# Keys turned by VectorE and DMA instead of TensorE, scores two halves later, and a new order on VectorE

### What does this kernel compute?

```python
u = rms_norm(h, g_mix)
z = u @ w_in                                   # (256, 1024) @ (1024, 3088)
gq, gk, gv, gg, ga, mq, mk, mv = split(z)
log_a = log_sigmoid(ga @ w_gla_a2 + b_gla_a) / 16
o_gla = gla_chunked(heads(gq), heads(gk), heads(gv), heads(log_a))   # 4 heads, chunks of 64
o_gla = rms_norm(o_gla, g_gla_out) * silu(gg)
q = rope(rms_norm(heads(mq), g_moba_q), positions)                   # 4 heads of 128
k = rope(rms_norm(heads(mk), g_moba_k), positions)
o_moba = moba_attention(q, k, heads(mv))       # 256 tokens: causal softmax attention
h = h + concat(o_gla, o_moba) @ w_out
...                                            # MLP of 4096, output gate
```

### Which lines change?

Four things: the rotated, normalised keys are transposed in 32x32 squares by VectorE and sent through HBM (`k_via`), and TensorE's eight transposes and ScalarE's copy of them fall away; the scores of each pair of heads stand two halves later in TensorE's program, and the transposed-A products of the linear attention two halves later as well; both round trips (keys and GLA operands) are put behind half 21's load, ahead of the rest of the weights, with the load of `g_ple` behind them; and VectorE's order is changed: the reduction of the queries' squares moves behind the GLA transposes, the trigonometric arguments are worked out earlier, and the transpose of the probabilities moves from before the states to behind them.

```diff
-Q_TURN, GLA_TURN, PROBS_TURN = 17, 22, 30
+Q_TURN, K_TURN, GLA_TURN, PROBS_TURN = 17, 21, 21, 30
...
-        squares = work[:, 0:T * NW]
+        squares_q = g_ple_b[:, :]
+        squares_k = work[:, 0:T * NW]
...
-        k_T = qk_T[:, HEADS * SEQ:].rearrange("p (h s) -> p h s", h=HEADS)
+        k_landed = qk_T[:, HEADS * SEQ:]
+        k_T = k_landed.rearrange("p (i h t f) -> p h t i f", i=4, h=HEADS, t=T)
...
+        k_squares = gla_T[:, :, :].rearrange("p b s -> p (b s)").rearrange("p (j b f) -> p j b f", j=4, b=8)
+        k_via = nc.dram_tensor("k_via", (4, SQ, 4, 8 * SQ), F32, kind="Internal").ap()
...
# SyncE
                 if i == 5:
-                    nc.sync.dma_start(g_ple_b[:, :], g_ple.partition_broadcast(P)).then_inc(ple_in, 16)
                     load(H_PP, cols_half(w_pp, 0, NW))
...
+                    if v == K_TURN:
+                        sp.wait_ge(k_squared, 1)
+                        turn_out(k_squares, k_via, k_out)
+                        sp.wait_ge(k_out, 16 * 4)
+                        nc.sync.dma_start(k_landed, k_via.rearrange("j q i x -> (j q) (i x)")).then_inc(k_in, 16)
                     if v == GLA_TURN:
                         sp.wait_ge(gla_squared, 2)
                         turn_out(gla_squares, gla_via, gla_out)
                         sp.wait_ge(gla_out, 16 * 4)
                         nc.sync.dma_start(gla_landed, gla_via.rearrange("j q i x -> (j q) (i x)")).then_inc(gla_in, 16)
+                        sp.wait_ge(msq_ready, 2)
+                        nc.sync.dma_start(g_ple_b[:, :], g_ple.partition_broadcast(P)).then_inc(ple_in, 16)
...
# ScalarE
-            act.wait_ge(msq_ready, 1)
-            rough_rsqrt(rs_q[:, :], ss_q[:, :], rough_qk, HD)
             group_out(1)
...
-            act.wait_ge(kT_done, 1)
-            nc.scalar.activation(k_T.rearrange("p (a h) s -> p a (h s)", a=2), ps[:, 6:8, :], ACT.Copy).then_inc(kT_copied, 1)
             split(17)
             split(18)
+            act.wait_ge(msq_ready, 2)
+            rough_rsqrt(rs_q[:, :], ss_q[:, :], rough_qk, HD)
             split(19)
...
# VectorE
             split(8)
-            mean_square(0, ss_q)
...
             split(14)
+            dve.wait_ge(qk_ready, 6)
+            nc.vector.transpose(k_squares.rearrange("p j (h t) f -> p t h j f", t=T),
+                                z[:, Z_MK, :, :].rearrange("p t (h j f) -> p t h j f", h=HEADS, j=4)).then_inc(k_squared, 1)
             split(15)
+            split(16)
...
-            split(16)
+            mean_square(0, squares_q, ss_q)
             split(17)
+            split(18)
+            dve.wait_ge(rough_qk, 2)
             link(nc.vector.tensor_scalar(ss_q[:, :], ss_q[:, :], 1.0 / HD, EPS, ALU.mult, ALU.add))
-            dve.wait_ge(rough_qk, 1)
             link(refine(rs_q[:, :], ss_q[:, :], nq[:, :]))
...
-            split(18)
             split(19)
...
             split(22)
-            dve.wait_ge(probs_ready, 2)
-            nc.vector.transpose(probs_squares.rearrange("p j b f -> p b j f"),
-                                probs.rearrange("p h (m j f) -> p (h m) j f", m=3, j=4)).then_inc(probs_squared, 1)
...
             last.then_inc(states_ready, 1)
+            dve.wait_ge(probs_ready, 2)
+            nc.vector.transpose(probs_squares.rearrange("p j b f -> p b j f"),
+                                probs.rearrange("p h (m j f) -> p (h m) j f", m=3, j=4)).then_inc(probs_squared, 1)
             split(23)
             split(24)
             split(25)
...
# TensorE
-            for v in (10, 11, 12, 13):
+            for v in (10, 11, 12, 13, 14, 15):
                 w_in_half(v)
...
+            w_in_half(16)
+            w_in_half(17)
             pe.wait_ge(decays_ready, 3)
             pe.wait_ge(gains_ready, 2)
-            pe.wait_ge(qk_ready, 6)
-            for hd in range(HEADS):
-                for t in range(T):
-                    c = ((hd % 2) * T + t) * P
-                    mm = nc.tensor.transpose(ps[:, 6 + hd // 2, c:c + P], z[:, Z_MK, t, hd * HD:(hd + 1) * HD], ident[:, :])
-            mm.then_inc(kT_done, 1)
-            for v in (14, 15):
-                w_in_half(v)
...
             pe.wait_ge(q_side_by_side, 1)
-            pe.wait_ge(kT_copied, 1)
+            pe.wait_ge(k_in, 16)
             scores(0)
             scores(1)
-            w_in_half(16)
+            w_in_half(18)
             scores(2)
             scores(3)
-            w_in_half(17)
+            w_in_half(19)
...
             # the transposed-A products of the linear attention
-            w_in_half(18)
-            w_in_half(19)
```

More of the change, by code:

```diff
@@ L244, in build @@
         q_squared, q_out, q_in, q_side_by_side = sem("q_squared"), sem("q_out"), sem("q_in"), sem("q_side_by_side")
-        kT_done, kT_copied = sem("kT_done"), sem("kT_copied")
+        k_squared, k_out, k_in = sem("k_squared"), sem("k_out"), sem("k_in")
         gla_ops, gla_squared, gla_out, gla_in, gla_side_by_side = (
@@ L314, in _ @@
             load_x(1)
+            nc.sync.dma_start(inv_b[:, :], inv_freq.partition_broadcast(P)).then_inc(inv_in, 16)
             for j in range(2, 4):
@@ L317, in _ @@
             load(H_GROUP[1], cols_half(w_in, 0, GROUP_COLS[1]))
-            nc.sync.dma_start(inv_b[:, :], inv_freq.partition_broadcast(P)).then_inc(inv_in, 16)
             for j in range(1, 4):
@@ L454, in _ @@
             split(4)
-            act.wait_ge(consts, 1)
-            nc.scalar.activation(triangles[:, 0, :], tri[:, :], ACT.Copy).then_inc(triangles_ready, 1)
-            nc.scalar.activation(triangles[:, 1, :], rest[:, :], ACT.Copy).then_inc(triangles_ready, 1)
             act.wait_ge(ga_done, 1)
@@ L467, in _ @@
             split(6)
+            act.wait_ge(consts, 1)
+            nc.scalar.activation(triangles[:, 0, :], tri[:, :], ACT.Copy).then_inc(triangles_ready, 1)
+            nc.scalar.activation(triangles[:, 1, :], rest[:, :], ACT.Copy).then_inc(triangles_ready, 1)
             act.wait_ge(neg_abs_ready, 1)
@@ L477, in _ @@
             act.wait_ge(z_ready, 1)
-            nc.scalar.activation(squares, z[:, Z_MQ, :, :].rearrange("p t n -> p (t n)"), ACT.Square).then_inc(sq_ready, 1)
+            nc.scalar.activation(squares_q, z[:, Z_MQ, :, :].rearrange("p t n -> p (t n)"), ACT.Square).then_inc(sq_ready, 1)
             split(9)
@@ L486, in _ @@
             nc.scalar.activation(decay[:, :, :, :].rearrange("p a t c -> p (a t c)"), ps[:, 4, 0:8], ACT.Exp).then_inc(decays_ready, 1)
-            act.wait_ge(msq_ready, 1)
-            rough_rsqrt(rs_q[:, :], ss_q[:, :], rough_qk, HD)
             group_out(1)
             act.wait_ge(z_ready, 2)
-            act.wait_ge(msq_ready, 1)
-            nc.scalar.activation(squares, z[:, Z_MK, :, :].rearrange("p t n -> p (t n)"), ACT.Square).then_inc(sq_ready, 1)
+            nc.scalar.activation(squares_k, z[:, Z_MK, :, :].rearrange("p t n -> p (t n)"), ACT.Square).then_inc(sq_ready, 1)
             split(12)
             split(13)
-            act.wait_ge(msq_ready, 2)
+            act.wait_ge(msq_ready, 1)
             rough_rsqrt(rs_k[:, :], ss_k[:, :], rough_qk, HD)
@@ L707, in _ @@
             split(1)
-            low_transposed(0, 2)
-            split(2)
-            low_transposed(0, 3)
-            dve.wait_ge(ga_hi_ready, 1)
-            nc.vector.tensor_tensor(ga_pack[:, :, LOWRANK:2 * LOWRANK], w_ga[:, :, :], ga_pack[:, :, 0:LOWRANK].bitcast(F32),
-                                    ALU.subtract).then_inc(ga_lo_ready, 1)
-            split(3)
             dve.wait_ge(inv_in, 16)
@@ L721, in _ @@
             link(nc.vector.tensor_scalar(turns[:, :], turns[:, :], -ROUND, None, ALU.add))
+            low_transposed(0, 2)
+            split(2)
             for part in (PI_A, PI_B, PI_C):
                 link(nc.vector.scalar_tensor_tensor(angle[:, :], turns[:, :], -part, angle[:, :], ALU.mult, ALU.add))
+            low_transposed(0, 3)
+            dve.wait_ge(ga_hi_ready, 1)
+            nc.vector.tensor_tensor(ga_pack[:, :, LOWRANK:2 * LOWRANK], w_ga[:, :, :], ga_pack[:, :, 0:LOWRANK].bitcast(F32),
+                                    ALU.subtract).then_inc(ga_lo_ready, 1)
+            split(3)
             link(nc.vector.tensor_scalar(angle[:, :], angle[:, :], PI_BELOW, -PI_BELOW, ALU.min, ALU.max))
@@ L748, in _, with mean_square @@
             nc.vector.tensor_tensor(la_lo[:, :, :], la[:, :, :], la_hi[:, :, :].bitcast(F32), ALU.subtract).then_inc(la_lo_ready, 1)
-            def mean_square(i, ssd):
+            def mean_square(i, squares, ssd):
                 dve.wait_ge(sq_ready, i + 1)
@@ L780, in _ @@
             split(11)
-            mean_square(1, ss_k)
+            mean_square(1, squares_k, ss_k)
             split(12)
@@ L784, in _ @@
             split(13)
-            dve.wait_ge(rough_qk, 2)
+            dve.wait_ge(rough_qk, 1)
             link(nc.vector.tensor_scalar(ss_k[:, :], ss_k[:, :], 1.0 / HD, EPS, ALU.mult, ALU.add))
@@ L1243, in _ @@
```

(26 more changed lines are left out.)

### Where does the old version spend its time?

One profiled execution on the slowest core, in us unless ns is written; L12 is line 12 of the kernel. 1 busy time (PEld: TensorE's weight loads), 2 busy tenths in 40 slices (PEclk: granted clock), 3 DMA queues, 4 the chain that ended last, 5 costly groups with the idle time before them and its releaser, 6 DMA issues.

```text
span 326.4 us, 4302 instructions
## 1 busy us (share of the span) xinstructions
PE 321.3 (98%) x1660; PEld 268.5 (82%) x1660; DVE 227.1 (70%) x328; ACT 183.8 (56%) x260; POOL 21.7 (7%) x33
## 2 busy tenths in 40 slices
PE   8999999999999999999999999999999999999995
PEld 4887888887878889888888888888888888888884
DVE  4688899988965679867565575475655754846863
ACT  3796875599465548653554455445434453635842
POOL 4005450003400000000000000000000000000000
PEclk9999999999999999999999999999999999999999
DMA  7988769594755453575555546556555555560002
GB/s 214 386 303 302 214 181 321 165 387 149 245 208 173 132 193 130 196 240 192 196 187 188 200 151 219 189 182 197 191 190 193 186 199 188 181 199 9 0 34 96
DMA packets 28408, 62.88 MB, mean 193 GB/s; under 512 B 2346, under 2 KB 4964, under 8 KB 28388
## 3 DMA queue, kind: packets, MB, share of 16 engines
q1 hardware_dynamic: 28368, 62.60, 57.1%
q10 hardware_dynamic: 20, 0.01, 0.0%
HBM read 59.72 MB, written 2.88 MB: 192 GB/s over the span
## 4 chain that ended last, share of the span: by engine, by line
PE 93%; DVE 4%; DMA 1%; ACT 0%; issue 0%; SPq 0%
PE ps L1368 18%; PE ps L1100 18%; PE ps L1101 17%; PE ps L1104 17%; PE ps L1371 9%; PE ps L1124 3%; PE ps L1131 2%; DVE w_lo L649 1%; DMA z<-in_w_ple_proj 1%; PE ps L1433 1%; PE ps L1434 1%; PE ps L1432 1%; PE ps L1152 1%; PE ps L1388 1%; PE ps L1147 1%; PE ps L1261 1%
## 5 line engine op out<-in xcount | busy, mean ns | idle before, releaser
L988 DVE TENSOR_TENSOR w_lo<-w_raw,w_hi 128x1024 fp32r<-128x1024 f32 x56 | 68.4, 1224 | 56.0 <-ACT w_hi L603 55.8
L603 ACT ACTIVATE w_hi<-w_raw 128x1024 fp32r<-128x1024 f32 x56 | 59.3, 1060 | 74.3 <-PE ps L1371 40.2
L1368 PE MATMUL ps<-act_hl,w_hi 128*128 128x512 f32 x248 | 77.8, 395 | 0.0
L649 DVE TENSOR_TENSOR w_lo<-w_raw,w_hi 128x1024 fp32r<-128x1024 f32 x48 | 60.7, 1281 | 15.2 <-ACT w_hi L383 14.9
L383 ACT ACTIVATE w_hi<-w_raw 128x1024 fp32r<-128x1024 f32 x48 | 50.4, 1058 | 29.6 <-PE ps L1104 29.5
L1100 PE MATMUL ps<-w_hi,mix_hi 128*128 128x512 f32 x160 | 62.5, 391 | 0.0
L1101 PE MATMUL ps<-w_lo,mix_hi 128*128 128x512 f32 x160 | 62.3, 389 | 0.0
L1371 PEld LDWEIGHTS ps<-act_hl,w_lo 128*128 128x128 f32 x248 | 46.6, 188 | 10.9
L1104 PE MATMUL ps<-w_hi,mix_lo 128*128 128x512 f32 x160 | 49.9, 389 | 0.0
L1371 PE MATMUL ps<-act_hl,w_lo 128*128 128x256 f32 x248 | 48.7, 278 | 0.0
L1368 PEld LDWEIGHTS ps<-act_hl,w_hi 128*128 128x128 f32 x248 | 38.2, 189 | 0.5
(11 more groups left out here) (232 smaller groups left out, 333.2 us busy)
## 6 DMA issues: line engine op xcount, KB each, us to landing
w_raw<-in_w_up SPq DMA_DIRECT2D x32, 512.0 KB, 4.1
w_raw<-in_w_down SPq DMA_DIRECT2D x32, 512.0 KB, 4.3
w_raw<-in_w_in SPq DMA_DIRECT2D x20, 512.0 KB, 5.1
w_raw<-in_w_out SPq DMA_DIRECT2D x8, 512.0 KB, 6.8
w_raw<-in_w_ple_gate SPq DMA_DIRECT2D x8, 512.0 KB, 4.0
w_raw<-in_w_in SPq DMA_DIRECT2D x4, 528.0 KB, 9.1
h<-in_x SPq DMA_DIRECT2D x2, 512.0 KB, 7.8
probs_via<-z SPq DMA_DIRECT2D x4, 192.0 KB, 3.5
```

Source lines behind the costliest of these rows:

```text
L603: nc.scalar.activation(halfmat(w_hi, v, 2), raw_half(v), ACT.Copy).then_inc(hi_done, 1)
L649: nc.vector.tensor_tensor(halfmat(w_lo, v, 2), raw_half(v), halfmat(w_hi, v, 2).bitcast(F32), ALU.subtract).then_inc(lo_done, 1)
L988: nc.vector.tensor_tensor(halfmat(w_lo, v, 2), raw_half(v), halfmat(w_hi, v, 2).bitcast(F32), ALU.subtract).then_inc(lo_done, 1)
L1368: nc.tensor.matmul(ps[:, bank + nt, :], wh[:, k, u], act_hl[:, 2 * j + k, :, :], start=j == 0 and k == 0, stop=False, skip_group_check=True)
```

### What were the times without the change?

| | |
|---|---|
| time, median of 3 runs | 328.64 us (328.29 to 329.14) |
| the profiled execution's own time, its span | 328.13 us, 326.4 us |
| TensorE matmul busy | 321.3 us, 98% |
| VectorE busy | 227.1 us, 70% |
| ScalarE busy | 183.8 us, 56% |
| share of the chain that ended last | PE 93%, VectorE 4%, DMA 1% |
| TensorE's granted clock | full in each slice |
| stage 40 to 60 us: TensorE, VectorE, ScalarE | 20.00, 19.76, 13.80 us busy of 20 |
| stage 60 to 80 us | 20.00, 17.97, 15.89 us |
| stage 80 to 100 us | 19.95, 15.92, 11.70 us |

### What was expected?

TensorE, issuing almost without a gap from 20 to 105 us, was taken as the bound. Output transposes: 80.2 + (92.00 - 80.55) + 1.77 = 93.4 us against 92.00 us, at worst +1.4 us; predicted 329.7 us, range 328.2 to 331.0 us.

### Faster or slower?

Change in run time: +0.4%.

| | before | after |
|---|---|---|
| median (lowest to highest) | 328.67 us (327.63 to 330.26), 20 runs | 329.84 us (328.88 to 331.49), 20 runs |
| ratio | | 1.004, 95% interval 1.0028 to 1.0052 |
| profiled execution, its span | 328.13 us, 326.4 us | 329.30 us, 327.6 us |
| TensorE matmul busy | 321.3 us | 319.6 us |
| VectorE busy | 227.1 us | 229.1 us |

What follows compares the result with a forecast made beforehand.

Steps and rivals of the forecast that it cites:

- Removing TensorE's eight key transposes: On TensorE: the keys' eight transposes go away, 1.03 us as counted, about 0.9 us net of overlap with the next matmul.
- The round trip that replaces them: Keys through HBM: back in SBUF at about 61 us, in time for scores starting near 66 us.
- The first masking moves to 66.8 us: On VectorE: with the scores two halves later, the first masking starts near 66.8 us instead of 64.59 us.
- the evacuation of group 4: On ScalarE: about 2 us later than 76.72 us; state matmuls ready near 78.1 us, data near 79, losing most of 0.9 us.
- the state copy: First state copy on VectorE: stays near 80.2 us instead of 80.55 us; 79.7 us if it can come early.
- The output transposes start at 93.4 us: On TensorE: 93.4 us against 92.00 us, at worst +1.4 us; +0.9 us with an early state copy; nothing regained later.
- the 5.05 us that the sum kept: Three splits on VectorE between the first state copy and the output transposes, taken as 5.05 us.
- the probabilities' transpose of 1.77 us: On VectorE: moved from before the state copy, with 0.84 us idle behind it, into the chain after it, adding 1.77 us.
- The way to the other side: Rival: VectorE keeps pace, TensorE waits for neither, 0.9 us stay gained: 327.7 us; chance of faster by over 0.3%: 0.15.
- The 1.2 us reduction: Rival's ground: VectorE is freed of a 1.2 us reduction early and less slowed beside GpSimd.

### Why was the prediction right?

The main cause of the loss: the first masking of the scores on VectorE starts 2.35 us later (66.94 against 64.59 us), and from it to TensorE's output transposes VectorE has 24.71 us of work in both kernels with too little idle time (2.65 us of 27.36 us before) to take that up. 1.17 us are absorbed, and 1.18 us arrive at TensorE, which has nothing later to make them up with. It starts late because the scores are two halves later on TensorE; that alone, in the kernel before, cost 2.25 us (330.84 against 328.59 us measured beside it; it still had the key transposes on TensorE).

VectorE itself would be late too: with the scores of the changed kernel put one half earlier it no longer waits for them, and still comes to the masking 1.68 us later than before. The key transpose is 1.09 us of this: added to the kernel before, it moved the masking by that much, and the kernel took 328.69 us, as before, for the idle time took it up. The rest, about 0.6 us, is the rest of the new order, in it the reduction of the queries' squares (1.18 us, now ahead of the masking; no run put it back alone). So moving the scores is only part of a cure.

Counted from TensorE's small chunk-sum products near 38 us, the masking starts at 29.06 us and the output transposes at 55.30 us in the changed kernel (329.84 us); with the scores one half earlier at 28.35 and 54.62 us (329.35 us), with the key transpose left out at 29.07 and 55.29 us (329.43 us; by the ratio to the kernel before it is as slow as the change, 1.0036 against 1.004), with both at 27.23 and 53.52 us (328.06 us). Of the last gain of 1.78 us, 1.04 us is three subtractions of VectorE behind the first state copy that took 3.69 us and not 4.73 us, because GpSimd was out of their way; so the pair proves two conditions at the masking, and not that the masking alone sets the end.

Point by point, the forecast of 329.7 us (measured 329.84 us):

- Removing TensorE's eight key transposes frees about 0.9 us. Right: the next half starts at 55.21 us instead of 56.05 us, and its second matmul at 55.44 us instead of 56.37 us, 0.93 us. The round trip that replaces them is in time: its load was issued at 58.97 us and took 3.3 us, so the keys were back at 62.3 us and not at 61 us, and TensorE takes them at 66.09 us with no wait.
- The first masking moves to 66.8 us, the evacuation of group 4 follows late, and TensorE loses most of the 0.9 us waiting for it at the state matmuls. Right: 66.94 us, a wait of 0.70 us, and the state copy at 80.34 us where 80.2 us was forecast. But the evacuation was forecast about 2 us later, and it came 1.19 us later, at 77.91 us against 76.72 us.
- The output transposes start at 93.4 us, or at 92.9 us if the state copy comes early, and nothing gives the time back after. Right in size: 93.18 us, and 234.4 us from there to the end in both kernels. Behind the state copy the way grew by 1.39 us and not by 1.77 us, as the three subtractions took 4.73 us and not the 5.05 us that the sum kept.
- The reason given for it was that the probabilities' transpose of 1.77 us was put behind the state copy. This step failed, though the sum stood. With the transpose put back in front the kernel took 329.62 us and the output transposes did not move (55.28 against 55.30 us, counted from TensorE's chunk-sum products). The 0.84 us of idle time that stood between the transpose and the state copy before are not there any more when the masking starts late: with the transpose in front, the state copy follows it with no idle time and comes 1.6 us later. So the transpose costs the same on either side, and the size came out for that reason and not for the one given. What the forecast booked under this transpose is the late start of the masking, carried through a full program.
- The way to the other side was that VectorE would keep pace and the 0.9 us would stay gained. It did not come, and its grounds did not hold. The 1.2 us reduction was not taken off VectorE but moved from 35.93 us to 60.52 us, still ahead of the masking. Where it had stood nothing was freed: from the subtraction in front of it to the rope it was 3.73 us before and 3.71 us after, since VectorE then waited 0.42 us for ScalarE, and a subtraction took 1.82 us beside GpSimd. The size lay near, though: with the scores one half earlier and the key transpose left out (scores then from untransposed keys) the kernel took 328.06 us, 0.18% under before.

The Trainium skill, Perfetto Trace Analysis, section Optimization Strategy, says that a kernel may have several regimes with another most-contended engine in each. The trace of the changed kernel agrees: over the span TensorE's matmuls are busy 98% and VectorE 70%, in these 26 us TensorE 92% and VectorE 94%.

### What carries over to other kernels?

Moving work off the engine with the highest busy share pays only if the engine that takes it has idle time in the same stretch and ahead of the same deadline; read that from the windows of the stretch, not from the page's shares. When one instruction starts at the later of two conditions of nearly equal length, taking one away gives nothing and taking the other away gives only the difference, and the pair tells what the start is worth: edit both before either is dismissed. Then read the rows between that start and the end as well, since part of the gain can come by another way, here 1.04 of 1.78 us by GpSimd. And in a program that runs without idle time, changing the order of two pieces moves the wait and not the end.

### What did the runs show of the hardware?

The same low-part subtraction on VectorE (128x1024, both inputs in SBUF) took 1.21 to 1.23 us alone and longer beside GpSimd's elementwise work: the one in front of the rope took 1.82 us in the changed kernel while GpSimd ran from 34.28 to 36.56 us, and two of them took 3.45 us, against 2.32 to 2.36 us elsewhere, beside GpSimd's rope products of the keys in both kernels. An instruction with one tensor input did not feel it: the 128x1024 reduction took 1.21 us in the kernel before while GpSimd worked beside it, and the probabilities' transpose took 1.77 us both in the changed kernel, inside GpSimd's 80.17 to 86.17 us, and in the kernel before from 77.93 us, where GpSimd began only at 79.01 us. So the order on VectorE is not quite neutral. In the changed kernel the reduction went out from beside GpSimd's first pair and a subtraction came in, which took 0.6 us longer there. VectorE's and GpSimd's timelines of before, then of after:

```profile
35.93 1.21 DVE L753 TENSOR_REDUCE ss_q<-work 128x8 f32<-128x1024 f32 x1
...
34.87 2.29 POOL L1074 TENSOR_TENSOR scratch<-z,rope 128x512 f32<-128x512 f32 x1
```

```profile
35.82 1.82 DVE L656 TENSOR_TENSOR w_lo<-w_raw,w_hi 128x1024 fp32r<-128x1024 f32 x1 [0.42 <-ACT w_hi L393]
...
34.28 2.28 POOL L1084 TENSOR_TENSOR scratch<-z,rope 128x512 f32<-128x512 f32 x1
```

In the run with the scores one half earlier and no key transpose GpSimd was done at 83.94 us and the three subtractions behind the transpose took 3.69 us, against 4.73 us in the changed kernel, where GpSimd worked on until 86.17 us; that, less 0.3 us by which its state copy came later than expected, is why this run beat its expectation at the output transposes: 53.52 us against 92.1 - 37.88 = 54.2 us after the chunk sums.

The Trainium skill, GPSIMD Engine Reference, section Specifications, says that GpSimd's SBUF interfaces are shared with VectorE and that VectorE's instructions with two SBUF inputs contend. By that rule the trace agrees: 1.82 us for such an instruction beside GpSimd, 1.21 us for the one-input reduction.
